# Applying the softmax denominator after the attention-value product instead of before it, with the product's operands exchanged

## The diff under test

The probabilities are no longer scaled by GpSimd; their transposes wait for the exponentials alone. The attention-value product now has the transposed probabilities of one head (128 columns) as the stationary operand and 64 value columns as the moving one: eight float32 matmuls per unit instead of four. Its result has the queries on the partitions, and VectorE multiplies it there by 1/sum into `osb`, after its fill. TensorE then does two transposes of 128x128 (`oT`, in a further PSUM bank of the four), after its fill, and the split into high and low part reads those.

```diff
--- before.py
+++ after.py
@@ -663,7 +663,7 @@
 
                 def probs_turned(un):
                     hold = unit(un)[3]
-                    w.wait_ge(pool, "probs", l, un)
+                    w.wait_ge(act, "exp", l, un, 3)
                     for n in range(2):
                         b = A.take(w, ("pT", l, un, n), (act, vec)[n], "pT", l, un, n)
                         bv = b[:, :].rearrange("p (h k q) -> p h k q", h=2, k=2)
@@ -672,19 +672,23 @@
 
                 def finish(un):
                     br, i, hh, hold = unit(un)
-                    b = A.take(w, ("pv", l, un), vec, "ol", l, un)
-                    bv = b[:, 0:256].rearrange("p (h q) -> p h q", q=128)
+                    b = A.take(w, ("pv", l, un), vec, "o", l, un)
                     w.wait_ge(act, "pT", l, un, 0)
                     w.wait_ge(vec, "pT", l, un, 1)
                     w.wait_ge(act, "va", l, 0)
                     w.wait_ge(act, "va", l, 1)
-                    for k in range(2):
-                        for g in range(2):
-                            v = 128 * br + g * 64
-                            op = e.matmul(bv[64 * g:64 * g + 64, :, :], va[:, k, v:v + 64], PTv[:, hold + g:hold + g + 3:2, k, :],
+                    for h in range(4):
+                        v = 128 * br + (h % 2) * 64
+                        for k in range(2):
+                            op = e.matmul(b[:, h * 64:(h + 1) * 64], PTv[:, hold + h, k, :], va[:, k, v:v + 64],
                                           start=(k == 0), stop=(k == 1))
                     op.then_inc(*cross.done("pv", l, un))
                     fill_next(1)
+                    b = A.take(w, ("oT", l, un), vec, "ol", l, un)
+                    bv = b[:, 0:256].rearrange("p (k t) -> p k t", t=128)
+                    w.wait_ge(vec, "o", l, un)
+                    turned(("oT", l, un), [bv[:, k, :] for k in range(2)],
+                           [osb[:, 64 * hold + k * 128:64 * hold + (k + 1) * 128] for k in range(2)])
 
                 for un in range(8):
                     br, i, hh, hold = unit(un)
@@ -1169,11 +1173,11 @@
                 def finish(un):
                     br, i, hh, hold = unit(un)
                     fill_next(1)
-                    w.wait_ge(cross, "pv", l, un)
+                    w.wait_ge(cross, "oT", l, un)
                     if br:
                         w.wait_ge(vec, "rope", l, 1, 1)
                     e.copy(outT[br].h[:, 2 * hh:2 * hh + 2, i * 128:(i + 1) * 128],
-                           A["pv", l, un][:, 0:256].rearrange("p (k t) -> p k t", t=128)).then_inc(*act.done("oh", l, un))
+                           A["oT", l, un][:, 0:256].rearrange("p (k t) -> p k t", t=128)).then_inc(*act.done("oh", l, un))
 
                 for un in range(8):
                     if un:
@@ -1825,10 +1829,20 @@
 
                 def finish(un):
                     br, i, hh, hold = unit(un)
+                    ri = smalls(96 + 48 * (un % 2))[3]
                     c = slice(i * 128, (i + 1) * 128)
                     fill_next(1)
+                    w.wait_ge(cross, "pv", l, un)
+                    w.wait_ge(vec, "ri", l, un)
+                    if un > 1:
+                        w.wait_ge(cross, "oT", l, un - 2)
+                    elif l:
+                        w.wait_ge(cross, "xoT", l - 1, 1)
+                    e.tensor_tensor(osb[:, 64 * hold:64 * hold + 256].rearrange("p (h d) -> p h d", d=64),
+                                    A["pv", l, un][:, 0:256].rearrange("p (h d) -> p h d", d=64),
+                                    ri.unsqueeze(2).to_broadcast([128, 4, 64]), ALU.mult).then_inc(*vec.done("o", l, un))
                     w.wait_ge(act, "oh", l, un)
-                    e.tensor_tensor(outT[br].l[:, 2 * hh:2 * hh + 2, c], A["pv", l, un][:, 0:256].rearrange("p (k t) -> p k t", t=128),
+                    e.tensor_tensor(outT[br].l[:, 2 * hh:2 * hh + 2, c], A["oT", l, un][:, 0:256].rearrange("p (k t) -> p k t", t=128),
                                     outT[br].h[:, 2 * hh:2 * hh + 2, c].bitcast(F32), ALU.subtract).then_inc(*vec.done("ol", l, un))
 
                 for un in range(8):
@@ -1901,6 +1915,7 @@
                     ri = smalls(96 + 48 * i)[3]
                     w.wait_ge(cross, "xpv", l, i)
                     w.wait_ge(vec, "xri", l, i)
+                    w.wait_ge(cross, "oT", l, 7)
                     e.tensor_tensor(xo[i].rearrange("p (h d) -> p h d", d=128), A["xpv", l, i][:, :].rearrange("p (h d) -> p h d", d=128),
                                     ri.unsqueeze(2).to_broadcast([128, 4, 128]), ALU.mult).then_inc(*vec.done("xo", l, i))
                 for i in range(2):
@@ -2363,20 +2378,8 @@
                     e.tensor_tensor(vt[:, i, :], vt[:, i, :], pr("clng"), ALU.mult).then_inc(*pool.done("vgain", l, i))
                     w.wait_ge(pool, "vgain", l, i)
                     e.tensor_tensor(vt[:, i, :], vt[:, i, :], pr("clnb"), ALU.add).then_inc(*pool.done("vn", l, i))
-
-                def probs_scaled(un):
-
-                    hold = unit(un)[3]
-                    ri = smalls(96 + 48 * (un % 2))[3]
-                    w.wait_ge(vec, "ri", l, un)
-                    e.tensor_tensor(Sv[:, hold:hold + 4, :], Sv[:, hold:hold + 4, :], ri.unsqueeze(2).to_broadcast([128, 4, T]),
-                                    ALU.mult).then_inc(*pool.done("probs", l, un))
-
-                probs_scaled(0)
                 w.wait_ge(vec, "qg", l, 1)
                 rope_sin(1, 1)
-                for un in range(1, 8):
-                    probs_scaled(un)
                 for kind, n, d in fills:
                     if kind == "merge" and n != 2:
                         w.wait_ge(vec, "mul", l, n, d)
```

## The computation

```python
def dense_block_attention(q, k, v):
    ...
    def one_block(qblk):
        s = jnp.einsum('bqkgd,bskd->bkgqs', qblk, k).astype(jnp.float32) * scale
        p = jax.nn.softmax(s, axis=-1)
        return jnp.einsum('bkgqs,bskd->bqkgd', p.astype(v.dtype), v)
    ...
# window_attention: the same with a mask and one sink logit per head in the softmax
...
    out_a = window_attention(aq, ak, av, a_sink)
    out_b = dense_block_attention(bq, bk, bv)
    u, v = jnp.split(jax.nn.gelu(cz, approximate=False), 2, axis=-1)
    out_c = spatial_gating(u, v, c_ln_g, c_ln_b, c_ws, c_bs)
    branches = jnp.stack([out_a, out_b, out_c], axis=2)
    gates = jax.nn.sigmoid(gate + b_gate).reshape(B, S, N_BRANCH, D_MODEL)
    merged = (jnp.einsum('bsnc,ncd->bsnd', branches, w_branch) * gates).sum(axis=2)
```

## The kernel as it stood

| | |
|---|---|
| median of 3 executions | 1560.81 us (1560.34 to 1562.73) |
| profiled execution, its own time | 1560.34 us |
| its span in the profile | 1558.5 us |
| TensorE busy | 1509.9 us (97% of the span) |
| VectorE busy | 1046.7 us (67%) |
| ScalarE busy | 792.9 us (51%) |
| GpSimd busy | 259.9 us (17%) |
| chain that ended last, by engine | PE 76%, DVE 13%, ACT 7%, DMA 2% |
| mean granted TensorE clock | 0.991 |

### One profiled run, no edit

The page is one execution under the profiler, slowest core; times in us unless marked ns, Lnnn a source line. Parts: engine busy times, 40 slices in busy tenths (PEclk is TensorE's granted clock), DMA queues, the critical chain, the costliest instruction groups (busy, mean ns, idle before and its releaser), DMA issues.

```text
span 1558.5 us, 24640 instructions
## 1 busy us (share of the span) xinstructions
PE 1509.9 (97%) x10095; PEld 1351.0 (87%) x10095; DVE 1046.7 (67%) x1688; ACT 792.9 (51%) x1373; POOL 259.9 (17%) x206
## 2 busy tenths in 40 slices
PE   9999999899999999999989999999999999999999
PEld 6889889799987889988879998787997899889887
DVE  5775686777756586579578874646585687666643
ACT  5555555366643446544456663453446764455532
POOL 2410132211101141142031110104010142100000
PEclk9989999999999999999999999999999999999999
DMA  8623355355554534255355555555321354555453
GB/s 318 238 99 119 102 210 191 135 202 190 179 216 177 193 118 150 88 186 198 125 189 175 179 201 189 191 186 200 109 67 52 108 166 148 196 187 187 157 189 117
DMA packets 40352, 258.17 MB, mean 166 GB/s; under 512 B 4512, under 2 KB 5168, under 8 KB 14000
## 3 DMA queue, kind: packets, MB, share of 16 engines
q1 hardware_dynamic: 35600, 238.44, 43.7%
q0 software_dynamic: 2272, 12.57, 2.2%
q10 hardware_dynamic: 2368, 5.58, 1.0%
HBM read 254.98 MB, written 1.07 MB: 164 GB/s over the span
## 4 chain that ended last, share of the span: by engine, by line
PE 76%; DVE 13%; ACT 7%; DMA 2%; issue 1%; POOL 1%; ACTq 0%; POOLq 0%; DVEq 0%; SPq 0%
PE ps L492 66%; DVE lows L1575 6%; ACT wh L1043 3%; PE ps L602 3%; PE ps L964 1%; DMA raw<-d_wst 1%; PE ps L977 1%; PE ps L700 1%; ACT arR L1556 1%; ACT S L1150 1%; DVE S L2291 1%; DVE xTr L1594 1%; PE ps L684 1%; PE ps L718 1%; PE ps L717 0%
## 5 line engine op out<-in xcount | busy, mean ns | idle before, releaser
L1575 DVE TENSOR_TENSOR lows<-raw,wh 128x1024 fp32r<-128x1024 f32 (+3 forms) x473 | 564.9, 1218 | 237.9 <-ACT wh L1043 237.5
L492 PE MATMUL ps<-xTr,wh 128*128 128x256 f32 (+2 forms) x3472 | 634.9, 285 | 8.5 <-DVE lows L1575 6.8
L492 PEld LDWEIGHTS ps<-xTr,wh 128*128 128x128 f32 (+2 forms) x3472 | 538.5, 190 | 18.0 <-issue 5.3
L1043 ACT CAST wh<-raw 128x1024 fp32r<-128x1024 f32 (+3 forms) x473 | 455.4, 989 | 171.0 <-DMA raw<-d_wst 141.5
L492 PE MATMUL ps<-xTr,lows 128*128 128x256 f32 (+1 forms) x1736 | 491.6, 283 | 0.0
L492 PEld LDWEIGHTS ps<-xTr,lows 128*128 128x128 f32 (+1 forms) x1736 | 330.5, 190 | 0.0
L492 PE MATMUL ps<-wh,arR 128*128 128x512 f32 x928 | 298.1, 399 | 7.1 <-DVE ar L1764 3.7
L492 PEld LDWEIGHTS ps<-wh,arR 128*128 128x128 f32 x928 | 175.3, 189 | 51.9 <-DVE ar L1764 5.4
L492 PE MATMUL ps<-lows,arR 128*128 128x512 f32 x464 | 183.8, 396 | 0.0
L492 PE MATMUL ps<-wh,xTr 128*128 128x512 f32 x480 | 152.7, 395 | 16.3 <-DVE xTr L1594 13.1
L492 PE MATMUL ps<-arR,wh 128*128 128x256 f32 (+1 forms) x832 | 148.7, 281 | 3.8 <-DVE lows L1575 3.6
(11 more groups left out here) (259 smaller groups left out, 1474.1 us busy)
## 6 DMA issues: line engine op xcount, KB each, us to landing
raw<-d_wst SPq DMA_DIRECT2D x196, 1024.0 KB, 4.8
raw<-d_wst SPq DMA_DIRECT2D x24, 512.0 KB, 3.5
raw<-d_wst SPq DMA_DIRECT2D x12, 896.0 KB, 4.5
raw<-d_wst SPq DMA_DIRECT2D x8, 672.0 KB, 4.7
ar<-d_lnp POOLq DMA_DIRECT2D x5, 1024.0 KB, 5.4
raw<-d_wst SPq DMA_DIRECT2D x8, 441.0 KB, 3.4
ar<-d_par POOLq DMA_DIRECT2D x2, 1192.0 KB, 9.6
ar<-d_scr POOLq DMA_DIRECT2D x1, 2048.0 KB, 8.8
```

What stands on the lines that cost most here:

```text
L492: op = e.matmul(out, s, m, start=start and i == 0, stop=stop and i == len(pairs) - 1)
L1043: e.copy(high_of(m), raw_of(m)).then_inc(*high.done(m))
L1575: e.tensor_tensor(low_of(m), raw_of(m), high_of(m).bitcast(F32), ALU.subtract).then_inc(*low.done(m))
```

## Forecast, written ahead of the run

The prediction took TensorE to bound attention: 21.4 us of added TensorE work over 16 units, plus 3 us of waits behind merges, minus 2 us of shrunken waits, about 22 us more; 1583 us, range 1576 to 1591, slower 0.96.

## Timing with the edit

The kernel now needs 1.1% more time.

The changed kernel takes 1576.45 us at the median of 4 executions (1572.67 to 1584.52), beside 1560.57 us for the kernel before (1559.93 to 1562.73) in the same comparison: a ratio of 1.0106, 95% interval 1.0084 to 1.0129, so 15.9 us slower. The profiled execution took 1578.58 us, its span is 1576.8 us.

A forecast was written before the change was run, and what follows sets the result against it.

The forecast's parts named there:

- The bottleneck: In both attention stretches TensorE sets the pace: of 205 us it waits only 5.0 us, all for VectorE.
- The product's new form: Attention-value product on TensorE: sixteen records take about 1.88 us a unit instead of 1.01 us, 0.87 us more.
- the forecast's rival: Attention-value product: weight loads hide, records cost by moving columns, 8 us saved, about 1559 us; faster 0.02, same 0.02.
- The transposes: Two new transposes on TensorE in each attention unit: four records at 0.12 us, about 0.47 us a unit.
- VectorE's scaling behind a merge: Units 5 to 7 of each layer: VectorE runs late, TensorE waits 0.5 us a unit, 3 us over six.
- The scaling on GpSimd gives back about nothing: Attention: GpSimd's scaling of the probabilities is off the path, so removing it gains about nothing.
- The waits given back: Attention: some of TensorE's 5.0 us of waits for VectorE shrinks, by about 2 us.

## Afterwards

### Why the forecast of slower was right, and which of its terms were not

**The main cause** of the 15.9 us is work added to TensorE, which was already the engine that set the pace. The attention-value product with the probabilities as the stationary operand takes sixteen records and 1.70 us a unit instead of eight records and 1.01 us. With this exchange alone (the scaling on GpSimd kept, the result read in the wrong layout), the kernel before took 6.4 us more (4.1 to 8.6), and each unit became 0.58 us longer. The two new transposes add 0.22 us a unit. Together that is 0.80 us, 12.8 us over the 16 units of two layers.

- **The bottleneck was named rightly.** The forecast held that TensorE sets the pace in attention. It waited 5.0 us in 205 us before, and what was put on it came out nearly in full: at a granted clock of 1.00 the stretch of five units went from 70.93 to 75.84 us.
- **The product's new form was over-sized: 0.87 us a unit forecast, 0.58 us measured.** The forecast took 0.12 us a record from the product of the same form in the kernel's last block, where the eight records' 0.94 us end at the start of the next product and hold a gap ahead of it. The records run at 1.70 / 16 = 0.106 us. Besides, 0.09 us vanished ahead of the product: the last split product stood 0.21 us ahead of the old form and stands 0.12 us ahead of the new one. That a quarter of the moving columns did not make a record cheap, as the forecast's rival would have had it, is measured; that the load of the stationary operand sets the record's price is argued, as no run changed its columns alone. It fits that a transpose, with 128 moving columns instead of 64 and the same 128 stationary ones, takes 0.106 us a record too (eight in 0.85 us). The Trainium skill ("TensorE: Matmul & The Clock Gate", section "LDWEIGHTS (loading the stationary operand)") gives the time of a weight load as its columns divided by 1.2, in ns; for 128 columns an estimate by that page is 107 ns. The spacing in the trace agrees, 0.106 us a record; the record of a single load is longer, 0.19 us, and the loads overlap.
- **The transposes were over-sized: 0.47 us a unit forecast, 0.22 us measured.** They were counted as four records; each is one record, two in all. They take 0.31 us, of which 0.09 us stood ahead of the scores before as well.
- **VectorE's scaling behind a merge was under-sized: 3 us forecast, 6.6 us measured,** 0.85 to 1.50 us in each of six units. The forecast took VectorE to be late there, with work still queued, and allowed 0.5 us. It was late in one unit of three, where TensorE stood for 1.50 us. In the other two it had caught up and itself waited 0.86 and 2.17 us for TensorE's merge (in the first layer); the forecast left out this chain of merge, multiplication by the gate, scaling and transposes, which cost 0.94 and 0.85 us without any lateness. With the scaling put ahead of the fill 1.1 us of the 6.6 us were left, and the kernel was 1.0061 of the time before instead of 1.0106.
- **"The scaling on GpSimd gives back about nothing" was wrong.** In attention TensorE never waited for GpSimd, but VectorE did not run freely beside it: a weight preparation that takes 1.23 us took 2.56 us when it started 0.42 us after GpSimd's 1.89 us began. With GpSimd's scaling alone taken away (the probabilities left undivided) the kernel took 3.4 us less (0.9 to 5.9), and TensorE's waits for these weights in attention fell from 6.1 to 1.8 us. The Trainium skill ("SBUF — State Buffer", section "SBUF: two separate sides") says that a VectorE instruction with two SBUF inputs contends with a GpSimd instruction that reads SBUF, and that the one that starts second blocks fully. The trace agrees to 0.14 us: GpSimd started first, its 1.89 us end at 129.21 us, 1.23 us more would be 130.44 us, and VectorE's instruction ended at 130.30 us.
- **The waits given back were under-sized: 2 us forecast, 4.9 us measured** (6.1 to 1.2 us in the attention of both layers). The forecast read them from 205 us that hold the attention of the first layer only, and took 2 us for both. Two things shorten them and overlap: the scaling gone (to 1.8 us by itself) and the time that the longer product leaves VectorE (to 3.4 us by itself). Over the whole span these waits went from 13.5 to 7.7 us; the other 0.9 us lie outside attention, and no run ties them to the change.

The sum by the measured terms is 12.8 + 6.6 - 4.9 = 14.5 us instead of 21.4 + 3 - 2 = about 22 us. A whole layer bears it out: half of each term, 6.4 + 3.3 - 2.6 us (this layer's waits for weights fell from 3.2 to 0.6 us), is 7.1 us, and from the first scores of the first layer to those of the second the changed kernel took 7.1 us more. The direction and the main mechanism were right, the size was not. Three errors made the forecast too high (the product by 4.6 us, the transposes by 4.0, the waits given back by 2.9) and one made it too low (the scaling behind a merge by 3.6). That the range, 1576 to 1591 us, still held the 1576.45 us, 0.45 us above its low end, is partly luck.

Executions at the same mean granted clock agree with the 14.5 us: those of the changed kernel at 0.991, the clock of the profiled execution before, had spans of 1572.8 to 1574.1 us, 14.3 to 15.6 us above its 1558.5 us. The rest of the 15.9 us, about 1.4 us, is put down to the granted clock; that is argued from the records and not tested. The executions of the changed kernel went from a span of 1570.8 us at a mean clock of 0.993 to 1582.7 us at 0.985. In the profiled execution the clock was 0.74 from 1180 to 1200 us, a mix of its full and its half level, where no dip stood before. TensorE had been busy for 19.97 of the 20 us ahead and was busy for 18.18 us of these, and nothing that the change touches runs there. The kernel before varied as well in the later runs, from 1557.8 to 1568.2 us, so these dips are not shown to come from the change.

### What to carry to other kernels

Moving a softmax denominator behind the value product takes work from the engines that scale, but where it needs the queries on the partitions and the next product needs the features there, TensorE pays for the turn. Price it by the number of records, with the time that a record of that form takes in a trace, and not by the moving columns alone: here a record with 128 stationary columns took 0.106 us with 64 moving columns as with 128. A step put behind a fill on one engine inherits every wait of that fill: ask what the engine waits for just ahead of it. An engine off the critical path can still be worth freeing, when its instruction makes the one beside it on another engine twice as long, as GpSimd's scaling did here (2.56 us instead of 1.23 us).

### What the runs showed of the hardware that was not expected

A transpose of 128x128 in float32 shows as one PE record and a float32 matmul as two; eight transposes, x8, took 0.85 us (136.32 to 137.17 us before), about the 0.106 us a record of the new product. After a split product TensorE started a product with a stationary operand of 64x128 or 128x64 0.21 us after the last record's start and one with 128x128 0.12 us after it, in the attention of both kernels.
